# The chunk inverse in packed 32x32 blocks, with X and its transpose carried

### Which function is being tuned?

```python
a = jnp.where(strict, jnp.einsum('bhncd,bhnjd->bhncj', kb, k) * decay, 0.0)
t_inv = lax.linalg.triangular_solve(eye + a, jnp.broadcast_to(eye, a.shape),
                                    left_side=True, lower=True, unit_diagonal=True)
u = t_inv @ vb
w = t_inv @ (kb * jnp.exp(g)[..., None])
```

### Which lines change?

The 64x64 inverses are held as 32x32 blocks on four groups of 32 partitions (20 sets: 16 pairs and 4 for the own chunk in the other direction). Masks by level are multiplied into A once, ahead of the levels (`level_masked`), and X and its transpose are both carried, so that no step transposes. Four levels grow the diagonal blocks; `cross` and `cross2` make the block between the two halves. VectorE empties the transpose and the middle product from PSUM, ScalarE X. The schedule has fewer dense units inside the inverse; the scan's columns and the decayed keys (GpSimd) are made ahead of it. 12 small transfers bring the masks in the packed order.

```diff
-START_FILL, INVERSE_FILL, MAPS_FILL, SCAN_FILL = (3, 0, 9), 1, 1, 3
+START_FILL, INVERSE_FILL, MAPS_FILL, SCAN_FILL = 3, 1, 1, 3
...
-    s += [("turn_x", 1, 0)]
-    fill(START_FILL[2])
-    for l in range(1, LEVELS):
-        for what in ("ax", "xax", "turn_x"):
+    s += [("key_lengths",), ("scan_columns",), ("decayed_keys",)]
+    fill(START_FILL)
+    for l in range(GROW):
+        for what in ("grow", "join") if l else ("grow",):
             for g in range(GROUPS):
                 s.append((what, g, l))
                 fill(INVERSE_FILL)
...
+    for what in ("cross", "cross2"):
+        for g in range(GROUPS):
+            s.append((what, g))
+            fill(INVERSE_FILL)
...
-                pairs(bank(g, GH), keys, keys).then_inc(kk_s[g], 1)
+                for i in range(GH):
+                    for x in range(2):
+                        for t in range(4):
+                            last = mm(bank(g, GH)[quarter(t), i, quarter(x)], keys(i, t), keys(i, t ^ x), start=True,
+                                      stop=True)
...
-            def blocks(g, lhs, rhs):
+            def blocks(g, at, lhs, rhs, out_of=0, rhs_of=0):
+
+                for i in range(g * GS, (g + 1) * GS):
+                    for t in range(4):
+                        last = mm(compact_bank(at)[quarter(t ^ out_of), i - g * GS, :], lhs(i, quarter(t)),
+                                  rhs(i, quarter(t)), start=True, stop=True)
...
+            def grow(g, l):
+                if l == 0:
+                    pe.wait_ge(seed_s, 1)
+                    blocks(g, g, each(n_c[0]), lambda i, rows: ident32[rows, :]).then_inc(gap_s[g], 1)
+                    return
+                pe.wait_ge(n_s, l)
+                pe.wait_ge(x_s[g], l)
+                blocks(g, g, each(n_c[l]), each(x_c)).then_inc(gap_s[g], 1)
+
+            def join(g, l):
+                pe.wait_ge(gev_s[g], l)
...
+                blocks(g, g, each(xt_c), each(g_c)).then_inc(join_s[g], 1)
+                if g == 1:
+                    pe.wait_ge(xt_s[0], l)
+                elif l > 1:
+                    pe.wait_ge(xt_s[1], l - 1)
+                blocks(g, 2, each(g_c), each(xt_c)).then_inc(join_s[g], 1)
...
+            def join(g, l):
+                act.wait_ge(join_s[g], 2 * l - 1)
+                A(of_group(x_c, g), compact_bank(g), ACT.Copy).then_inc(x_s[g], 1)
...
+            def grow(g, l):
+                dve.wait_ge(gap_s[g], l + 1)
+                eye = ident32[:].unsqueeze(1).broadcast_to([P, GS, Q])
+                V.tensor_tensor(of_group(g_c if l else x_c, g), compact_bank(g), eye, ALU.add)\
+                    .then_inc(gev_s[g] if l else x_s[g], 1)
+
+            def join(g, l):
+                dve.wait_ge(join_s[g], 2 * l)
+                V.tensor_copy(of_group(xt_c, g), compact_bank(2)).then_inc(xt_s[g], 1)
...
-            def turn_x(g, l):
-                if l < LEVELS - 1:
-                    pool.wait_ge(xt_s[g], l + 1)
-                    widen(G, z_wide[:, g], inv_t[:, g], l + 1).then_inc(z_s[g], 1)
...
+            def seed():
+
+                pool.wait_ge(seed_s, 2)
+                pool.wait_ge(maskc_s, 1)
+                for l in range(1, LEVELS):
+                    level_masked(G, l).then_inc(n_s, 1)
+
+            def decayed_keys():
+
+                pool.wait_ge(scol_s, 1)
+                pool.wait_ge(kcopy_s, H)
+                for b in range(NB):
+                    G.tensor_tensor(k_run[:, b], k_tok[:, b], over(run[:, 2, b, :], P), ALU.mult).then_inc(krun_s, 1)
```

More of the change, by code:

```diff
@@ L41 @@
 HALO_M = 32
+Q = C // 2
+SETS = NB + 1
+SH = SETS * H
+GS = SH // GROUPS
+GROW = LEVELS - 1
 SLAB = 2048
@@ L97 @@
 M_INC64 = M_FOLD + C
[L98 to L101, removed]
+M_DIR = M_INC64 + DIRS * C
+M_OFF = M_DIR + NB * C
+N_KEPT = M_OFF + LEVELS * C
+M_TRI = N_KEPT
+M_WIDE = M_TRI + (LEVELS - 1) * C
 N_MASK = M_WIDE + LEVELS * P
@@ L178, in make_schedule @@
               2: {k: [("small", k + 2)] for k in range(KD - 2)},
-              3: {3: [("tokens", 0)], 5: [("tokens", 1)], 7: [("spread", 0), ("spread", 1), ("gate_sums",)]},
+              3: {1: [("compact_masks",)], 3: [("tokens", 0)], 5: [("tokens", 1)], 7: [("spread", 0), ("spread", 1), ("gate_sums",)]},
               4: {1: [("decay", 0), ("decay", 1), ("coefficients", 0), ("coefficients", 1)]}}
@@ L339, in encoder_block @@
         ring_c = sb("ring_c", [P, SLOTS_C - 1, SLAB])
[L340 to L345, removed]
+        yx = sb("yx", [P, 2, GROUPS, GB, H, C])
+        y, ax = yx[:, 0], yx[:, 1]
+        a_wide = sb("a_wide", [P, SLAB])
+        z_wide = sb("z_wide", [P, SLAB])
         own_decay = sb("own_decay", [P, H, C])
@@ L401, in encoder_block, with by_set @@
-        u_back, w_back = (by_head(y_lin, i) for i in range(2))
-        step_map = [None, *(by_head(a_lin, i) for i in range(4)), *(by_head(ax_lin, i) for i in range(2))]
+        def by_set(lin):
+            return lin.rearrange("p (i n) -> p i n", i=SH)
+        A_N, X_N = NB * H * C, SH * Q
+        a_t = c_lin[:, 0:A_N].rearrange("p (g b h n) -> p g b h n", g=GROUPS, b=GB, h=H)
+        a_all = c_lin[:, 0:A_N].rearrange("p (b h n) -> p b h n", b=NB, h=H)
+        x_c, xt_c, g_c = (by_set(c_lin[:, A_N + i * X_N:A_N + (i + 1) * X_N]) for i in range(3))
@@ new lines, in encoder_block @@
+        C_SPARE = A_N + 3 * X_N
+        mask_c = c_lin[:, C_SPARE:C_SPARE + SETS * GROW * Q].rearrange("p (b l n) -> p b l n", b=SETS, l=GROW)
+        off_c = c_lin[:, A_N:A_N + GROW * Q].rearrange("p (l n) -> p l n", l=GROW)
+        n_c = [by_set(lin[:, i * X_N:(i + 1) * X_N]) for lin in (z_lin, a_lin) for i in range(LEVELS // 2)]
+        inc_c, dir_c = [dirs_c[:, d] for d in range(DIRS)], dirs_c[:, DIRS:]
+        tri_x = by_set(z_lin[:, 0:SH * C])
+        k_run = yx_lin.rearrange("p (b h n) -> p b h n", b=NB, h=H)
@@ L403, in encoder_block @@
+        a_wide_slot = a_lin
+        w_map = [by_head(c_lin[:, at:at + HP], 0) for at in (0, HP, C_SPARE, C_SPARE + HP)]
+        own_diag_lin, own_rows_lin = c_lin[:, A_N:A_N + HP], c_lin[:, A_N + X_N:A_N + X_N + HP]
+        u_back, w_back = by_head(z_lin[:, SH * C:], 0), by_head(c_lin[:, A_N + 2 * X_N:], 0)
+        step_map = [None, *(by_head(a_lin, i) for i in range(4)), *(by_head(yx_lin, NB - 2 + i) for i in range(2))]
         own_q_lin, own_q = z_lin[:, 0:HP], [by_head(z_lin, d, C) for d in range(DIRS)]
-        own_q_last_lin, own_q_last = z_lin[:, NB * HC:NB * HC + HC], by_head(z_lin[:, NB * HC:], 0, C)
+        own_q_last_lin, own_q_last = z_lin[:, NB * HC:SH * C], by_head(z_lin[:, NB * HC:], 0, C)
@@ L541, in spread_over, with of_group, compact_bank, quarter @@
             return m.unsqueeze(1).unsqueeze(1).broadcast_to([P, GB, H, C])
[L543 to L547, removed]
+        def of_group(t, g):
+            return t[:, g * GS:(g + 1) * GS, :]
+        def compact_bank(e):
+            return extra[:, e, 0:GS * Q].rearrange("p (i n) -> p i n", n=Q)
+        def quarter(t):
+            return slice(t * Q, (t + 1) * Q)
+        def level_masked(eng, l):
+            half, m = (slice(0, Q), mask_c[:, :, l, :]) if l < GROW else (slice(Q, C), None)
+            m = m[:, 0:NB] if l < GROW else dir_c[:, :, half]
+            m_back = mask_c[:, NB, l, :] if l < GROW else inc_c[1][:, half]
+            eng.tensor_tensor(n_c[l][:, 0:NB * H].rearrange("p (b h) n -> p b h n", b=NB), a_all[:, :, :, half],
+                              m.unsqueeze(2).broadcast_to([P, NB, H, Q]), ALU.mult)
+            return eng.tensor_tensor(n_c[l][:, NB * H:], a_all[:, 0, :, half],
+                                     m_back.unsqueeze(1).broadcast_to([P, H, Q]), ALU.mult)
         def small_cols(at, n):
@@ L589, in factors @@
             b_of, f_of = (beta[:, g * GB:(g + 1) * GB, d * H:(d + 1) * H] for d in (1, 0))
-            eng.tensor_tensor(y[:, g], over(f_of, C), spread_over(inc64[0]), ALU.mult)
-            link(eng.tensor_tensor(ax[:, g], over(b_of, C), spread_over(inc64[1]), ALU.mult))
+            eng.tensor_tensor(y[:, g], over(f_of, C), spread_over(inc_c[0]), ALU.mult)
+            link(eng.tensor_tensor(ax[:, g], over(b_of, C), spread_over(inc_c[1]), ALU.mult))
             return eng.tensor_tensor(y[:, g], y[:, g], ax[:, g], ALU.add)
@@ L629, in _ @@
             sp.dma_start(p_t[:], p_own).then_inc(p_in_s, 16)
-            for s in LOADS[2:]:
+            for s in LOADS[2:SLOTS_A]:
+                load(s)
+            from_dirs = masks_in[:, M_INC64:M_OFF].rearrange("p (i n) -> p i n", n=C)
+            from_off = masks_in[:, M_OFF:M_OFF + GROW * C].rearrange("p (l n) -> p l n", n=C)
+            for t in range(4):
+                rows, h = quarter(t), t % 2
+                for x in range(2):
+                    sp.dma_start(dirs_c[rows, :, quarter(x)], from_dirs[rows, :, quarter(x ^ h)]).then_inc(maskin_s, 16)
+                sp.dma_start(off_c[rows], from_off[rows, :, quarter(h)]).then_inc(maskin_s, 16)
+            for s in LOADS[SLOTS_A:]:
```

(164 more changed lines are left out.)

83 lines of the change are left out of this document (24 added, 59 removed).

### What does the profiler show before the change?

The page is one execution under the profiler, slowest core; times in us unless marked ns, Lnnn a source line. Parts: engine busy times, 40 slices in busy tenths (PEclk is TensorE's granted clock), DMA queues, the critical chain, the costliest instruction groups (busy, mean ns, idle before and its releaser), DMA issues.

```text
span 375.3 us, 5710 instructions; the slowest of 8 cores (367.3 to 375.3 us)
## 1 busy us (share of the span) xinstructions
PE 322.8 (86%) x2454; PEld 214.3 (57%) x2454; DVE 138.0 (37%) x262; ACT 96.6 (26%) x195; POOL 61.6 (16%) x44
## 2 busy tenths in 40 slices
PE   0679998959689999989999899997889999795853
PEld 0669896859689976757657465554335333321233
DVE  1753576697736443214733722212111000000114
ACT  5631678315302021021041111234131111000132
POOL 1660132634202252240001200000000000000000
PEclk9986996977957999999999999998999999989995
DMA  7997030030030049980505385699999999999800
GB/s 199 318 331 257 3 115 0 2 112 2 0 114 0 2 160 298 354 311 2 191 35 225 114 335 225 238 320 335 309 328 339 342 336 350 345 347 339 327 0 28
DMA packets 13192, 74.94 MB, mean 200 GB/s; under 512 B 1264, under 2 KB 3952, under 8 KB 4592
## 3 DMA queue, kind: packets, MB, share of 16 engines
q1 hardware_dynamic: 13168, 74.59, 57.8%
HBM read 74.32 MB, written 0.26 MB: 199 GB/s over the span
## 4 chain that ended last, share of the span: by engine, by line
PE 66%; DVE 14%; DMA 11%; ACT 4%; issue 3%; POOL 1%; SPq 0%; DVEq 0%; ACTq 0%; POOLq 0%
PE dense L939 26%; PE extra L747 10%; DMA ring_c<-stream 8%; PE dense L675 3%; PE extra L767 3%; DMA xn<-x_in 2%; PE dense L676 2%; PE dense L677 2%; DVE n_lo L1241 2%; PE extra L830 2%; PE extra L797 2%; PE dense L979 2%; PE extra L840 2%; PE dense L955 2%; DVE y L1370 1%
## 5 line engine op out<-in xcount | busy, mean ns | idle before, releaser
L675 PE MATMUL dense<-n_hi,kv_hi 128*128 128x264 f32 x128 | 45.1, 353 | 15.7 <-DVE kv_lo L512 12.7
L677 PE MATMUL dense<-n_hi,kv_lo 128*128 128x264 f32 x128 | 40.6, 317 | 0.0
L676 PE MATMUL dense<-n_lo,kv_hi 128*128 128x264 f32 x128 | 40.6, 317 | 0.0
L675 PEld LDWEIGHTS dense<-n_hi,kv_hi 128*128 128x128 f32 x128 | 28.6, 224 | 18.1 <-DVE kv_lo L512 13.1
L546 POOL TENSOR_TENSOR z_wide<-ring_c,masks 128x1024 f32<-128x1024 f32 x10 | 24.5, 2466 | 58.2 <-ACT ring_c L1088 58.2
L939 PE MATMUL dense<-ring_b,k_t 128*64 128x512 f32 x80 | 29.1, 597 | 1.0 <-issue 1.0
L676 PEld LDWEIGHTS dense<-n_lo,kv_hi 128*128 128x128 f32 x128 | 28.7, 224 | 0.3 <-issue 0.2
L677 PEld LDWEIGHTS dense<-n_hi,kv_lo 128*128 128x128 f32 x128 | 28.4, 222 | 0.0
L747 PEld LDWEIGHTS extra<-ax,z_wide 128*128 128x128 f32 x160 | 21.9, 219 | 9.0 <-issue 4.9
L939 PE MATMUL dense<-ring_b,k_tok 128*64 128x512 f32 x56 | 23.1, 628 | 3.9 <-DMA ring_b<-stream 3.9
L747 PE MATMUL extra<-ax,z_wide 128*128 128x64 f32 x160 | 23.0, 305 | 3.9 <-DVE ax L1401 3.9
(11 more groups left out here) (297 smaller groups left out, 521.9 us busy)
## 6 DMA issues: line engine op xcount, KB each, us to landing
ring_a<-stream SPq DMA_DIRECT2D x28, 1024.0 KB, 13.4
ring_b<-stream SPq DMA_DIRECT2D x28, 1024.0 KB, 13.1
ring_c<-stream SPq DMA_DIRECT2D x7, 1024.0 KB, 9.2
a_wide<-stream SPq DMA_DIRECT2D x3, 1024.0 KB, 13.6
xn<-x_in SPq DMA_DIRECT2D x4, 528.0 KB, 9.6
masks<-masks_in SPq DMA_DIRECT2D x1, 1344.0 KB, 14.9
ring_a<-stream SPq DMA_DIRECT2D x2, 512.0 KB, 9.4
h_t<-x_own SPq DMA_DIRECT2D x1, 256.0 KB, 13.9
```

Of the source, the lines that this page charges most:

```text
L675: mm(o, kv_hi[:, i % 2, w], n_hi[:, k, t], start=first_k, stop=False)
L676: mm(o, kv_hi[:, i % 2, w], n_lo[:, k, t], start=False, stop=False)
L677: last = mm(o, kv_lo[:, i % 2, w], n_hi[:, k, t], start=False, stop=last_k)
```

### How long did it take before?

| | |
|---|---|
| median of 2 runs | 376.63 us (375.63 to 377.63) |
| profiled execution, its own time | 377.55 us |
| span of its slowest core (of 367.3 to 375.3) | 375.3 us |
| PE busy | 322.8 us (86%), x2454 |
| PE weight loads busy | 214.3 us (57%) |
| DVE busy | 138.0 us (37%) |
| ACT busy | 96.6 us (26%) |
| POOL busy | 61.6 us (16%) |
| HBM read | 74.32 MB, 199 GB/s over the span |
| chain that ended last | PE 66%, DVE 14%, DMA 11%, ACT 4%, issue 3% |

### What did the forecast say?

TensorE was taken to be full in the inverse and weights to bind at the end. About 4 us there and 6 us at the start make 10; less 2 us, 8.5 are left: 368 us, range 355 to 386.

### Did it help?

Run time went up by 1.2%.

The changed kernel takes 382.25 us (median of 11 runs, 379.64 to 387.31) against 377.69 us for the kernel before in the same rounds (10 runs). The ratio is 1.0116, 95% interval 1.0085 to 1.0146: slower by about 1.2%. The chip has a second, slower state, and every ratio with an interval is formed from executions outside it. The profiled execution of the changed kernel took 387.57 us, with cores from 369.6 to 385.8 us. Core 0, which has 375.3 us here and 368.8 us before, is read in what follows; its 6.5 us are more than the 4.6 us by which the medians of the kernel differ.

The account below looks back on a forecast made before the run.

Parts of the forecast that it names:

- The bound: TensorE full between 104 and 185 us, in the inverse; in the last stage the weights bind, ending a 31.5 us link.
- The small products: In the inverse: 17 ns per 32x32 record, half of 34 ns; 1.36 us a round, 41 us for 30 rounds.
- So TensorE gains only about 4 us there: In the inverse: old rounds and turns 47.5 us, new rounds 41 us, key products 1.1 us more a group.
- The prediction's strongest rival: In the inverse: each instruction has its own cost; 34 ns a record gives 405 us, 25 ns 386; slower by over 2%: 0.25.
- The start: Ahead of the inverse: about 6 us gained as y and the widening go, with the gap and part of the cold stretch.
- The weight stream: Last stage: 2 us taken off, as buffers over key and value projections fill later and dense units move behind the scan.

### Why was the prediction wrong?

It forecast 368 us, faster by 2.4%, in a range from 355 to 386 us; measured were 382.25 us and a ratio of 1.0116. The range holds the time, but the change went the other way. The main cause of the measured outcome: TensorE runs out of instructions in the new inverse. 30 rounds of 80 small records with as many weight loads use up 16 KB of instructions in a few microseconds, and TensorE then stands still, for 2.6 us at most, until the next fetch is in, 17.2 us in all on core 0. With half of the small products replaced by one large product per round, which holds the array at least as long with about half of the instructions, the idle time was gone and the kernel took 0.968 of the time before and not 1.012.

A second cost stands beside it: the change also thinned the schedule. Put on the old inverse alone, this made the kernel 10 us slower. With the same thin schedule the old inverse takes 388.47 us and the packed one 382.25 us, so the packing itself gains some 6 us. The supply of instructions is called the main cause because taking it away alone turned the result, and putting the dense units back did not (ratios of 1.027 and 1.037).

- **The bound.** It said that TensorE is full in the inverse and that the weight stream binds at the end. The first held before the change, the second before and after: the last slab landed 18.4 us before the end on core 0, and 18.9 us after the change. After the change TensorE was busy for only 43.2 of the 60 us from 100 to 160 us.
- **The small products.** It took 17 ns a record and 41 us for 30 rounds, 4 us gained. The array did better: 13 ns a record, 29.7 us for 2,240 of them, and 11 ns at full clock (80 records in 0.9 us). This agrees with what the Trainium skill says (TensorE: Matmul & The Clock Gate, "Part 3: Packing small matmuls"), that products on different 32x32 tiles run at the same time. The array's part of the term was too high.
- **The step that failed.** "So TensorE gains only about 4 us there" took the records' time on the array for the whole time. Missing was the term for their supply: 16 more fetches in the kernel and 17.2 us of idle time. With it a small record costs about 21 ns. The prediction's strongest rival, that each instruction has its own cost, pointed the right way and gave 386 us at 25 ns a record; that this is near the measured time is luck, for 122 records in a row run at 10 ns each and then none for 1.75 us. Its other figure, 405 us at 34 ns, is a slip: 376.6 + 34 + 6.5 - 6 is 411.
- **The start.** 6 us were to come from the stretch ahead of level 1 (the first level that grows the blocks), as VectorE's mask product y and the widening go. They didn't come. Level 1 starts at 90.14 us on core 0, where it started at 88.55 us, although 5 dense units and not 12 stand ahead of it. TensorE waits 7.9 us for VectorE there, which makes the scan's columns from 83.5 to 88.3 us, work that the change has moved to this place. In the old inverse y took 5.7 us of VectorE, but dense units ran beside it and TensorE waited 1.1 us there and 4.0 us in the middle of level 1. The clock of the first rounds did come back sooner (1.00 from 100 to 110 us, for 0.55), but it didn't stay: 0.86 from 100 to 160 us, for 0.93.
- **The weight stream.** It took off 2 us for key and value projections that end later and units that move behind the scan. That was too little. Before the change 42 units stood between the start of the inverse and the maps, after it 36, and the last key and value projection moved to the last step but one of the inverse. With this thinner schedule put on the old inverse alone the kernel took 388.47 us and not 378.11, 10 us more, from the stream, the start and the clock together. In the changed kernel the first map, the step after the inverse, starts at 177.6 us on core 0, as before at 177.7, with six units fewer done; by 240 us 2.2 MB fewer have been streamed, and those are the 6.5 us by which that core ends later. That the range held the time is in part luck: the array was quicker than assumed, while the stops, the start and the stream cost more.
- **Why the schedule can't be put back.** Two units a round gave a ratio of 1.027 and 12 units ahead of the inverse 1.037. Both start the stream sooner, and the fetches, which share the DMA engines with it, then left TensorE idle for up to 6.4 us at a time. With every second product left out of most rounds, the second unit a round did no harm (0.953, and 0.960 with one). That a fetch waits in line behind weight packets is the reading that fits; where it waits was not measured.

The Trainium skill describes the refill (Runtime: NRT & Kernel Launch, "Instruction fetch mechanics"): blocks of 16 KiB, 256 instructions, the next fetched while the present one runs. The trace agrees on the size, with 128 records and their 128 loads between two stops. The Trainium skill calls, in the same section, the cost of crossing from one block to the next mostly hidden; that held in the old inverse, which has no such gap, and not in the new one, where such gaps take 17.2 us on core 0, so here the measurement decides.

### What carries over to other kernels?

Count the instructions of a stretch as well as its array time: here some 4 us passed from one stop to the next (142.71 to 146.81 us), and where 256 matmuls and weight loads last less than that, smaller tiles stop paying, however well they pack. Look for idle time that ends with "issue" in the middle of a run of like instructions, and for the instruction queue's traffic in the same microseconds. And where the last slab sets the end, judge a change by the bytes streamed when the stream becomes unbroken: 2.2 MB less by 240 us went with 6.5 us more on core 0, 4.1 MB less with 12.1 us more on core 2.

### What did the runs show of the hardware?

- Four 32x32 float32 products side by side, with 32 columns, take 11 ns a record at full clock (80 records in 0.9 us), a third of the 34 ns of a 64x64 one and a tenth of the 108 ns of a 128x128 one, both with 64 columns.
- In the two fetches looked at closely TensorE went on 2.4 to 2.6 us after a 16 KB instruction fetch had begun on idle DMA engines, and it did 128 records with their loads between two stops. The longest stop in the change was 2.6 us; while weights streamed at about 300 GB/s there were stops of up to 6.4 us.
- With the stops the granted clock was 0.86 over 60 us, in which TensorE was busy for 43.2 us. In the same rounds with a large product in each and the stops gone it was 0.97, with 56.7 us busy.
